# A hybrid decoder step: another order of units in the gated stage, and GpSimd's clearing transfer and taps rearranged

### What does this kernel compute?

```python
mod = jax.nn.silu(c) @ w_ada + b_ada
h = _rmsnorm(x, norm_mix_g) * (1 + sc1) + sh1
z, xbc, dt_raw, glu_in, gate_ssd, gate_conf = _split(h @ w_in, IN_SPLITS)
...
u_a, u_g = jnp.split(glu_in, 2, axis=-1)
u = u_a * jax.nn.sigmoid(u_g)
v, cconv_new = _causal_dwconv(u, cconv0, conf_conv_w, conf_conv_b)   # 31 taps per channel
v = jax.nn.silu(_layernorm(v, conf_ln_g, conf_ln_b))
conf_branch = v @ w_conf_out
mixed = (jax.nn.sigmoid(gate_ssd) * ssd_branch + jax.nn.sigmoid(gate_conf) * conf_branch) @ w_o
```

### What does the change do?

The `c` unit moves from behind the two `p` units to between them. The transfer that clears `y_rows` is issued before GpSimd's loop of taps. GpSimd's two loops over the four groups become one: each group does its state taps, waits for its own samples and does its last taps before the next group begins. VectorE's, ScalarE's and TensorE's code is not edited; TensorE, ScalarE and SyncE follow the order of `WOVEN`.

```diff
@@ -55,7 +55,7 @@
 XBC_UNITS = "pp" + "ap" * 8 + "pp"
 SO_UNITS = "apapapapapapapap"
 
-WOVEN = "ppca" * 8
+WOVEN = "pcpa" * 8
 WO_UNITS = "pppppppp"
@@ -794,6 +794,8 @@
             gp.wait_ge(S["usamp_ready"], 1)
             pool.link(gp, gp.memset(zeros, 0.0))
+            gp.dma_start(y_rows.rearrange("(p r) n -> p r n", p=P),
+                         zeros.unsqueeze(1).broadcast_to([P, 9, HALF])).then_inc(S["state_copy"], 16)
 
             def tap(g, k, first, last):
@@ -807,9 +809,6 @@
                 pool.link(gp, gp.tensor_copy(uvs[:, 4 * g:4 * g + 4], bc(CONF_B[:, 4 * g:4 * g + 4], NS)))
                 for k in range(CK - 1):
                     tap(g, k, 0, min(NL, CK - 1 - k))
-            gp.dma_start(y_rows.rearrange("(p r) n -> p r n", p=P),
-                         zeros.unsqueeze(1).broadcast_to([P, 9, HALF])).then_inc(S["state_copy"], 16)
-            for g in range(4):
                 gp.wait_ge(S["tails_ready"], 4 * (g + 1))
                 for k in range(CK - NL, CK):
                     tap(g, k, CK - 1 - k, NL)
```

### What did one profiled run look like?

The page is one execution under the profiler, slowest core; times in us unless marked ns, Lnnn a source line. Parts: engine busy times, 40 slices in busy tenths (PEclk is TensorE's granted clock), DMA queues, the critical chain, the costliest instruction groups (busy, mean ns, idle before and its releaser), DMA issues.

```text
span 2031.4 us, 37094 instructions
## 1 busy us (share of the span) xinstructions
PE 1830.9 (90%) x15393; PEld 1488.0 (73%) x15393; DVE 1067.5 (53%) x2065; ACT 283.2 (14%) x729; POOL 321.8 (16%) x482
## 2 busy tenths in 40 slices
PE   7599996999999999998999999999989898777774
PEld 3168886888689989998776768889876675555552
DVE  3139996889455466674565564545333322233225
ACT  1010000001320111111222230021221000000002
POOL 1048881000000000000121120020011111111101
PEclk9799998999999999999999999999979999999997
DMA  9975556556675657667454436775459999999994
GB/s 372 396 276 166 192 166 234 166 182 210 205 249 179 229 205 265 209 206 233 126 161 142 120 125 249 254 245 170 167 229 419 423 421 423 424 422 412 399 362 159
DMA packets 243974, 517.65 MB, mean 255 GB/s; under 512 B 18080, under 2 KB 208732, under 8 KB 213716
## 3 DMA queue, kind: packets, MB, share of 16 engines
q1 hardware_dynamic: 233053, 499.47, 67.1%
q0 software_dynamic: 10784, 16.21, 2.2%
HBM read 501.06 MB, written 39.51 MB: 266 GB/s over the span
## 4 chain that ended last, share of the span: by engine, by line
PE 65%; DMA 21%; POOL 8%; DVE 2%; issue 2%; ACT 1%; SPq 1%; DVEq 0%; POOLq 0%; ACTq 0%
PE bank L1489 31%; DMA ring<-in_w_exp_down 14%; PE bank L1744 6%; PE bank L1436 6%; PE bank L2026 4%; POOL work L804 3%; PE bank L1464 3%; PE bank L2049 3%; POOL work L803 3%; DMA ring<-in_w_ada 3%; DMA x_keep<-xT 1%; DMA y_rows<-work 1%; PE bank L1759 1%; PE bank L1776 1%; PE bank L1730 1%
## 5 line engine op out<-in xcount | busy, mean ns | idle before, releaser
L1489 PE MATMUL bank<-hT,ring 128*128 128x144 f32 x1984 | 261.7, 290 | 16.4 <-ACT ring L995 16.4
L1489 PEld LDWEIGHTS bank<-hT,ring 128*128 128x128 f32 x1984 | 252.0, 192 | 30.5 <-ACT ring L995 16.6
L1489 PE MATMUL bank<-xT,ring 128*128 128x144 f32 x2048 | 263.6, 287 | 4.3 <-DVE ring L2298 2.4
L1489 PEld LDWEIGHTS bank<-xT,ring 128*128 128x128 f32 x2048 | 257.0, 191 | 5.0 <-DVE ring L2298 2.9
L1489 PEld LDWEIGHTS bank<-work,ring 128*128 128x128 f32 x1904 | 234.7, 190 | 10.8 <-issue 10.3
L1489 PE MATMUL bank<-work,ring 128*128 128x144 f32 x1904 | 239.2, 287 | 0.1
L1436 PE MATMUL bank<-hT,ring 128*128 128x288 f32 x768 | 189.7, 409 | 3.1 <-DVE hT L2221 3.1
L1436 PEld LDWEIGHTS bank<-hT,ring 128*128 128x128 f32 x768 | 146.3, 191 | 44.1 <-issue 4.1
L2289 DVE TENSOR_TENSOR ring<-ring 128x1024 f32<-128x1024 f32 x53 | 66.2, 1248 | 169.2 <-DMA ring<-in_w_in 69.9
L2802 DVE TENSOR_TENSOR work<-bank,work 128x128 f32<-128x128 f32 x32 | 9.3, 292 | 264.8 <-PE bank L2026 264.8
L2026 PE MATMUL bank<-work 128*64 128x128 f32 x2048 | 123.0, 281 | 25.4 <-DMA work<-in_w_exp_up 12.2
(11 more groups left out here) (449 smaller groups left out, 1971.8 us busy)
## 6 DMA issues: line engine op xcount, KB each, us to landing
ring<-in_w_in SPq DMA_DIRECT2D x52, 2048.0 KB, 8.4
ring<-in_w_ada SPq DMA_DIRECT2D x48, 2048.0 KB, 12.5
ring<-in_w_exp_down SPq DMA_DIRECT2D x32, 2048.0 KB, 28.0
work<-in_w_exp_gate SPq DMA_DIRECT2D x16, 2048.0 KB, 27.6
work<-in_w_exp_up SPq DMA_DIRECT2D x16, 2048.0 KB, 27.9
ring<-in_w_exp_gate SPq DMA_DIRECT2D x16, 2048.0 KB, 27.6
ring<-in_w_exp_up SPq DMA_DIRECT2D x16, 2048.0 KB, 28.1
ring<-in_w_conf_out SPq DMA_DIRECT2D x8, 2048.0 KB, 8.4
```

Source lines behind the costliest of these rows:

```text
L1489: mm = nc.tensor.matmul(bank_[:, HT * q:HT * (q + 1)], weights(kk), right(kk), start=first and kk == 0, stop=last and kk == HK - 1, skip_g ...
```

### How fast was the old version?

| what | value |
|---|---|
| median of three runs | 2024.37 us (2023.39 to 2030.55) |
| the profiled execution's own time | 2033.26 us |
| its span | 2031.4 us |
| TensorE busy, matmuls | 1830.9 us (90%) |
| VectorE busy | 1067.5 us (53%) |
| GpSimd busy | 321.8 us (16%) |
| ScalarE busy | 283.2 us (14%) |
| granted TensorE clock, mean | 0.968 |

### What was expected?

It took TensorE to set the pace in the gated stage. Losses of 25, 8 and 5 us (38) minus a 20 us gain made 18, shaded to 16, on 2024 us: 2040 us, range 2024 to 2058.

### Faster or slower?

Change in run time: +1.7%.

The changed kernel took 2060.28 us (median of four runs, 2055.26 to 2437.56) against 2023.88 us before (2021.03 to 2030.55). The ratio is 1.0167, 95% interval 1.0129 to 1.0205, which on 2023.88 comes to 2057.7 us, 33.8 us more than before. It leaves out the run of 2437.56 us, in which the granted clock was 0.738, against 0.959 to 0.964 in the other three. The profiled execution took 2063.69 us by itself, with a span of 2061.5 us and a mean granted clock of 0.959, 0.009 lower than before.

A forecast was written before the change was run, and what follows sets the result against it.

The forecast's parts named there:

- The gain of GpSimd's part: Gated stage: clearing y_rows ahead of GpSimd's loop gains 20 us, from TensorE's 16.4 us idle wait and about 3.6 us.
- the 3.6 us put down for all but the long stop: Gated stage: about 3.6 us gained from idle time and clock in quads beside GpSimd's loop, an estimate.
- The stops at the transitions: Gated stage: TensorE waits for VectorE's first weight sum at seven transitions, 25 us, plus 8 us in all beside GpSimd.
- The 3.6 us forecast for one: One transition: the sum ends 7.5 us after the second product, TensorE needs it after 3.9, so stops 3.6 us.
- The 2 us more beside GpSimd: Where GpSimd's spread groups fall beside VectorE, about four transitions lose some 2 us more, 8 us in all.
- the last term: Lower clock after the transition stops, and the last quad's taps behind the last product: 5 us, estimates.
- The sum: Whole kernel: 38 us of losses minus 20 us gain, some 18 us slower, shaded to 16.
- the first two terms: The 20 us gain of GpSimd's part, and the transition stops of 25 us plus 8 us beside GpSimd.
- the third: The 5 us added for lower clock after the stops and for the last quad's taps.
- the clock's term: The lower clock after the transition stops, forecast within 5 us that also held the last quad's taps.
- GpSimd's spread groups: Experiments' rival: groups spread over quads VectorE had for itself cost the time; GpSimd's part alone 2024 to 2060 us; no chance given.
- The late load of the second product's weights: Experiments' rival: second product's weights take the first's slot, come late and hold VectorE up, 55.9 us of waits; no chance given.

### Why was the prediction wrong?

The forecast was 2040 us, 2024 to 2058, slower; the kernel took 2060.28. The range was missed by little (by the ratio of 1.0167 the kernel comes to 2057.7 us), but the change is 33.8 us by that ratio, about twice the 16 us forecast. The direction and the mechanism held.

The main cause of the loss is the order of units. The gated stage is eight quads of four units, so there are seven transitions from one quad to the next. At each, VectorE gates the finished quad, which frees TensorE's banks, does five taps, and then forms the first weight sum that TensorE needs for the next quad. With the convolution-gate unit moved between the two products, too little work of TensorE's is left to cover that time. With the order alone changed the kernel took 2075.15 us (ratio 1.0232); with all of the change except the order, 2003.63 us (ratio 0.9885). The place of the sums behind the gating doses the loss: no taps ahead of them, 2029.71 us; five, as in the change, 2060.28; ten, 2092.81.

Point by point, in the gated stage, where the old order with GpSimd's new part is the yardstick (365.94 us, of which TensorE was busy 365.46):

- **The gain of GpSimd's part, put at 20 us, was 25.2 us** (391.10 to 365.94). The idle time fell by 20.3 us (20.73 to 0.48): 16.4 us is the stop behind ScalarE's wait for the clearing, as forecast, and the rest are short waits for weight sums. The same 2336 matmuls took 4.9 us less (370.37 to 365.46), since the long stop and one of 1.90 us had lowered the clock: the 32 matmuls behind them took 6.75 and 5.83 us in place of 4.08. So the 3.6 us put down for all but the long stop measured 8.8 us.
- **The stops at the transitions, put at 25 us and 8 us more where GpSimd works beside VectorE, were 29.8 us**: 21.6 us for the sum and 8.2 us for the gated bank, 4.0 to 4.7 us at each of the seven transitions, 4.3 us on average. The 3.6 us forecast for one was short by 0.7. The 2 us more beside GpSimd were too much: where its late taps slow VectorE's first ones, the stop is 4.2 us, and behind a quad that lies beside its long group the gating is late, but VectorE is alone again and the two waits together are 4.0 to 4.7 us.
- **The step that failed is the last term, "I add 5 us" for the lower clock behind these stops and the last quad's taps. It measured about 21 us.** The stage's matmuls took 381.36 us in place of 365.46, 15.9 us more. Of these, 1.3 us lie in the stage's first product (49.7 us up to the next unit, in place of 48.4), ahead of the first of these stops and behind one of 3.07 us that both kernels have; 14.6 us lie behind the seven stops, 2.1 us for each, with a granted clock that was at 0.50 behind the one looked at and at 1.00 again 4 us after it. Behind the stage, where the normalisation waits for the last quad's taps, it took 133.1 us up to the sixth modulation unit from there, in place of 127.1 us: 6.0 us more. The normalisation's first sum began 25.6 us behind the stage's end, 22.1 before the change, and in the 29 us from 541 us on, which hold it, the clock was 0.82, against 1.00 in the same stretch before the change.
- **The sum** is then 29.6 us more idle and 15.9 us more busy time in the stage, 6.0 us behind it, less 25.2: 26.3 us. The spans differ by 30.1. The other 3.8 us lie in the later phases, and the profile with GpSimd's part alone has them too (1408.9 us from that modulation unit to the end, 1408.7 with the whole change, 1404.9 before); single profiles do not tell whether they are the change's.

The errors in the first two terms hid part of the third: the gain was 5.2 us larger and the stops 3.2 us shorter than forecast, and had they come out as forecast, the kernel would have been 8.4 us slower still. Shading the sum from 18 to 16 us widened the miss.

That the clock's term goes with the stops can be read from the other runs against the same 365.46 us. With the sums ahead of the taps, three long stops of some 4.5 us are left, and the matmuls took 373.70 us: 8.2 us more, of which 7.6 us lie behind the stops, 2.5 for each. With ten taps ahead, seven stops of 7 to 10 us, they took 384.91 us: 19.5 us more, 2.8 a stop. The Trainium skill's page "TensorE: Matmul & The Clock Gate", section "Part 1: The HAM clock gate", has the clock at either full or half rate by how busy the engine has lately been; the trace agrees, with 0.50 behind a stop of 4.03 us and 1.00 in quads that don't stop.

Two rivals fell. GpSimd's spread groups do not cost by themselves: with them and the old order TensorE was idle for 0.48 us of the stage. In the new order, three of the waits for the gated bank (2.4 to 2.6 us each) come behind quads in which GpSimd worked. The late load of the second product's weights, for which VectorE waited 55.9 us in all, is not what TensorE mainly waited for: with the sums ahead of the taps there is no stop for a sum left, though VectorE still waits 26.8 us for loads. It may have a share in what that kernel still loses, 14.2 us of stops for the gated bank where GpSimd's group has slowed VectorE as well; no run separates the two.

The clearing transfer's early place takes away a stop of 16.4 us in the old order only. In the new one, with the clearing left behind GpSimd's loop, ScalarE still waited 20.2 us for it, but TensorE did not wait for ScalarE. It lost 3.1 us to a load of weights that was under way beside the clearing and took 18.6 us, and 4.2 us at the next transition, where VectorE, which had waited 19.5 us for the same weights, gated late.

### What carries over to other kernels?

A unit of work that waits for no other engine is cover: before moving it, ask which engine's answer comes due in the time it covered, and count the answer from the last product (here 8.2 us of gating, taps and sum against 4.3 us of work left). Price a stop of TensorE with what the clock takes back after it: here 4.3 us of idle time brought 2.1 us more on average. When a change has two parts, run each alone: here a gain of 1.15% was hidden under a loss that needed none of it.

### What did the runs show of the hardware?

The length of a stop alone does not give its price in clock. In the changed kernel four stops of 4.0 us left the next 48 matmuls at 7.49 to 7.79 us in place of 6.04; with ten taps ahead of the sums, stops of 7 to 10 us left them at 8.36 to 8.96. A wait of 2.42 us for the gated bank left the next 16 matmuls at 3.73 us in place of 2.20. In the kernel before, a wait of 1.90 us left the next 32 at 5.83 us in place of 4.08, while waits of 1.2 us left the next 16 at 2.23. But in the kernel with the order alone changed, two waits of 3.11 us left the next 48 at 6.12 us, with a granted clock of 1.00. What decides between them, no run shows.

VectorE's taps and GpSimd's start in turns. In the kernel before, this stretch of the timeline has both engines at work:

```profile
287.00 0.46 POOL L803 TENSOR_TENSOR work<-work,vcol 128x128 f32<-128x128 f32 x1
287.13 0.62 DVE L2340 SCALAR_TENSOR_TENSOR stat<-work,vcol,stat 128x256 f32<-128x256 f32 x1
287.55 0.51 POOL L804 TENSOR_TENSOR work<-work 128x128 f32<-128x128 f32 x1
287.67 0.67 DVE L2340 SCALAR_TENSOR_TENSOR rs<-work,vcol,rs 128x256 f32<-128x256 f32 x1
288.14 0.48 POOL L803 TENSOR_TENSOR work<-work,vcol 128x128 f32<-128x128 f32 x1
288.26 0.63 DVE L2340 SCALAR_TENSOR_TENSOR stat<-work,vcol,stat 128x256 f32<-128x256 f32 x1
```

and this one VectorE alone:

```profile
429.06 0.48 DVE L2340 SCALAR_TENSOR_TENSOR stat<-work,vcol,stat 128x256 f32<-128x256 f32 x1
429.45 0.48 DVE L2340 SCALAR_TENSOR_TENSOR rs<-work,vcol,rs 128x256 f32<-128x256 f32 x1
429.85 0.48 DVE L2340 SCALAR_TENSOR_TENSOR stat<-work,vcol,stat 128x256 f32<-128x256 f32 x1
```

From one tap to the next it is 0.57 us beside GpSimd (287.13 to 288.26 for two) and 0.40 us alone. The Trainium skill's page "SBUF — State Buffer", section "Who interferes with whom", says that a VectorE instruction with two inputs in SBUF contends with a GpSimd instruction that reads SBUF; the alternating starts agree. The surprise is how little it cost: with 175 us of GpSimd's work beside the stage and the old order, TensorE lost half a microsecond.
